# Moving bank 7's work among the ten steps of an attention head

## The chip, the core and the metric

The kernel runs on one core of a Trainium2 chip. Its engines have a queue each and meet only through semaphores: PE (TensorE, matmuls), DVE (VectorE), ACT (ScalarE), POOL (GpSimd), and SP, which issues most transfers. The metric is the device time of one execution in microseconds, the median of the runs. All data are float32, and each product is formed from high and low halves, as three matmuls.

## The reference, cut to what matters

```python
def q_block(args):                       # one block of 128 queries, all heads
    qn_i, qr_i, i = args
    sc = (einsum('bqhd,bkhd->bhqk', qn_i, k_nope)
          + einsum('bqhr,bkr->bhqk', qr_i, k_rope)).astype(float32) * scale
    q_chunk = (i * Q_BLOCK + arange(Q_BLOCK)) // CHUNK
    mask = key_chunk[None, :] <= q_chunk[:, None]      # causal by chunks of 64
    sc = where(mask[None, None], sc, neg)
    p = softmax(sc, axis=-1)
    return einsum('bhqk,bkhd->bqhd', p, v)
...
x = x + (g_a * (attn @ w_o_attn) + g_b * sgu) @ w_out
x = x + hier_moe(rmsnorm(x))
return rmsnorm(x)
```

There are 1024 tokens, 8 heads, 96 columns of a query (64 plain, 32 rotary) and 64 of a value. Everything outside the attention heads is the same in both kernels.

## The kernel before

The stages run one after another: norm and transpose, latent projections, attention by heads (about 103 to 266 us of the span), the gMLP units, the gated mix, the output projection with the router, 35 blocks of experts, and the final norm. PE is given work without a break where that can be had, and the orders of PE, DVE and ACT are written out by hand, each in a loop of its own over the heads `h` and over `NC` = 10 steps `n`.

A step handles one chunk: the probabilities of two query tiles (a pair `m` = 0 to 3) against 256 keys (`c` = 0 to `m`), so steps 0; 1, 2; 3, 4, 5; and 6 to 9 belong to the four pairs. In a step:

- PE (L764 to L785) transposes the chunk's probabilities (`prob_transposes`, L702), multiplies the transposes of two steps ago by the values (`values`, L740), and at steps 0, 1, 3 and 6 computes scores of two query tiles further on (`scores`, the last matmul is L687's mask).
- ACT copies the transposed chunk to its high half (`probs_high`, L1123), and takes the exponentials (`exponent`, L1132).
- DVE takes the row maxima (`row_max`, L1454) and the low half of the chunk (`probs_low`, L1487).

PE's matmuls write to eight banks of PSUM. Scores use banks 0 to 3, transposes 4 and 5, the values 6. **Bank 7** is used by two kinds of work in turn:

- `job(h + 1, j)`, j = 0 to 3: the queries (j = 0, 2: six matmuls) and keys (j = 1, 3: three) of the next head. DVE reads a query job (`q_tmp`, L1445), ACT then copies it to `q_hi` (L1103); ACT reads a key job (`k_hi`, L1105), then DVE (`k_lo`, L1448).
- `spread_sums(g)`, g = 2h or 2h + 1 for half a head: four transposes (L719) that lay the inverse row sums (`inverse_sums`, L1460) over the partitions. DVE's `outputs(g)` (L1479) then reads the bank and scales the output.

Bank 6 holds half a head's output (pairs 0, 1 or 2, 3). When its last `values` is done, ACT copies one part (`outputs`, L1112), DVE adds the other (`halves_added`, L1472), and `o_added` then lets the next half's first `values` begin. `o_ready` counts DVE's `outputs`. An instruction that waits holds back all that stands behind it on its engine.

Of the kernel before, what the change touches and what calls it, by code (L numbers as in the profile page):

```python
# [95 lines left out]
def build(nc, a, out, stop_after=None):  # L96
    base = 16512

    with ExitStack() as ctx:
# [472 lines left out]
        def _(pe):  # L572
# [56 lines left out]
            if "A" in on:  # L629
# [10 lines left out]
                def job(h, j):  # L640

                    hh, hl = h_hi[h % 2], h_lo[h % 2]
                    if j == 0:
                        pe.wait_ge(sem("hw_split"), h + 1)
                    b = job_bank(h, j)
                    if h == 0:
                        if j == 2:
                            pe.wait_ge(sem("v_even"), 2)
                        elif j == 3:
                            pe.wait_ge(sem("q_tmp_ready"), 1)  # L650
                    elif h == 1 and j == 0:
                        pe.wait_ge(sem("v_even"), NT // 2)
                        pe.wait_ge(sem("v_odd"), NT // 2)
                    elif j == 1:
                        pe.wait_ge(sem("q_tmp_ready"), 2 * h + j // 2 + 1)
                    elif j == 0 or h < 2 and j == 2:
                        pe.wait_ge(sem("kv_lo_ready"), 2 * h + j // 2)
                    else:
                        pe.wait_ge(sem("o_ready"), 2 * (h - 1) + j // 3)
                    cs = slice((j // 2) * HALF, (j // 2 + 1) * HALF)  # L660
                    if j in (0, 2):
                        for k in range(2):
                            mm = mm3(pe, ps[:, b, :], (hh[:, k * P:(k + 1) * P], hl[:, k * P:(k + 1) * P]),
                                     (c_hi[:, 1 + k, cs], c_lo[:, 1 + k, cs]), k == 0, k == 1)
                    else:
                        mm = mm3(pe, ps[0:NOPE, b, :], (hh[:, 256:320], hl[:, 256:320]),
                                 (c_hi[:, 0, cs], c_lo[:, 0, cs]), True, True)
                    mm.then_inc(sem("job_done"), 1)
# [38 lines left out]
                def spread_sums(g):  # L707

                    h = g // 2
                    pe.wait_ge(sem("rl_ready"), g + 1)  # L710
                    if g % 2 == 0 and h + 1 < HEADS:
                        pe.wait_ge(sem("q_tmp_ready"), 2 * h + 4)
                    elif g % 2 and h + 2 < HEADS:
                        pe.wait_ge(sem("kv_lo_ready"), 2 * h + 5)
                    else:
                        pe.wait_ge(sem("o_ready"), g)
                        pe.wait_ge(sem("kv_lo_ready"), 2 * HEADS)
                    for i in range(4):
                        mm = pe.transpose(ps[:, 7, i * P:(i + 1) * P],  # L719
                                          rl[:, 4 * g + i:4 * g + i + 1].to_broadcast([P, P]), ident[:, :])  # L720
                    mm.then_inc(sem("sums_spread"), 1)
# [43 lines left out]
                for h in range(HEADS):  # L765
                    s = NT * h
                    ahead = h + 1 < HEADS
                    for n in range(NC):
                        if n == 6 and ahead:
                            scores(s + 8)  # L770
                        elif n in (0, 1, 3):
                            scores(s + 2 + 2 * OF[n][0])
                        if n == 3 and h:
                            spread_sums(2 * h - 1)
                        if n == 6:
                            spread_sums(2 * h)
                        prob_transposes(h, n)
                        if NC * h + n >= 2:
                            values(NC * h + n - 2)
                        if n == 6 and ahead:  # L780
                            scores(s + 9)
                        elif n in (0, 1, 3):
                            scores(s + 3 + 2 * OF[n][0])
                        if n in (0, 1, 4, 7) and ahead:
                            job(h + 1, (0, 1, 4, 7).index(n))  # L785
                values(NC * HEADS - 2)
                values(NC * HEADS - 1)
                spread_sums(2 * HEADS - 1)
# [255 lines left out]
        def _(act):  # L1044
# [52 lines left out]
            if "A" in on:  # L1097
# [52 lines left out]
                for h in range(HEADS):  # L1150
                    s = NT * h
                    ahead = h + 1 < HEADS
                    for n in range(NC):
                        probs_high(h, n)
                        if n == 1 and h:
                            outputs(2 * h - 1)
                        if n == 4:
                            outputs(2 * h)
                            exponent(s + 7)
                        if n in (6, 7) and ahead:  # L1160
                            exponent(s + 2 + n)
                        if n == 0 or n == 1:
                            exponent(s + 2 + 2 * n)
                        if n == 1 and ahead:
                            job_high(h + 1, 1)
                        if n == 0 or n == 1:
                            exponent(s + 3 + 2 * n)
                        if n == 3:
                            exponent(s + 6)
                        if n in (0, 5, 7) and ahead:  # L1170
                            job_high(h + 1, {0: 0, 5: 2, 7: 3}[n])
                outputs(2 * HEADS - 1)
            if "O" in on:
                act.wait_ge(sem("o_ready"), NQ // 4)
# [160 lines left out]
        def _(dve):  # L1335
# [102 lines left out]
            if "A" in on:  # L1438
# [70 lines left out]
                for h in range(HEADS):  # L1509
                    s = NT * h  # L1510
                    ahead = h + 1 < HEADS
                    for n in range(NC):
                        if n == 6 and ahead:
                            row_max(s + 8)
                        elif n in (0, 1, 3):
                            row_max(s + 2 + 2 * OF[n][0])
                        if n == 6:
                            outputs(2 * h)
                        probs_low(h, n)
                        if n == 1 and h:  # L1520
                            halves_added(2 * h - 1)
                        if n == 4:
                            halves_added(2 * h)
                        if n == 3 and h:
                            outputs(2 * h - 1)
                        if n == 6 and ahead:
                            row_max(s + 9)
                        elif n in (0, 1, 3):
                            row_max(s + 3 + 2 * OF[n][0])
                        if n == 2:  # L1530
                            inverse_sums(2 * h)
                        if n == 8:
                            inverse_sums(2 * h + 1)
                        if n in (0, 1, 4, 7) and ahead:
                            job_read(h + 1, (0, 1, 4, 7).index(n))
                halves_added(2 * HEADS - 1)
                outputs(2 * HEADS - 1)
            if "O" in on:
# [472 lines left out]
```

## Time and profile before

| | |
|---|---|
| Median of three runs | 1171.23 us (1167.63 to 1171.6) |
| The profiled execution | 1171.23 us |
| Its span in the trace | 1169.4 us |
| PE busy | 1113.0 us, 95% of the span |
| DVE busy | 724.3 us, 62% |
| ACT busy | 558.6 us, 48% |
| Chain that ended last | PE 81%, DVE 9%, ACT 4%, DMA 3% |

Busy time is the union of the instructions' spans on an engine. Matmuls overlap one another in it, and their ends are modelled, so PE counts as busy through short waits too. The time a group of matmuls takes up is therefore read here from the start of its first to the start of what follows.

### The profile page before, as it was taken

Reading aid. Unit: us, or ns where it says so; the run is one execution under the profiler, and the core shown is the slowest. Engines: PE = TensorE matmul, PEld = TensorE weight load, DVE = VectorE, ACT = ScalarE, POOL = GpSimd, SP = SyncE. Lnnn points to the kernel's source line nnn. Section 1 sums busy time; section 2 is a strip of 40 time slices with the busy share of each in tenths; the row PEclk is TensorE's granted clock in tenths of the full one; section 3 lists DMA queues with packets and bytes.
Section 4 is the critical chain, followed back from the end, with each engine's and each line's share of the span. In section 5 each row is a group of like instructions: output and inputs, shape, how many; then the busy total and the mean of one; then the engine's idle time right before and its main releaser. Section 6 shows DMA issues by size and latency. Waiting matters only on the chain.

```text
span 1169.4 us, 17702 instructions
## 1 busy us (share of the span) xinstructions
PE 1113.0 (95%) x6477; PEld 961.1 (82%) x6477; DVE 724.3 (62%) x939; ACT 558.6 (48%) x737; POOL 390.4 (33%) x269
## 2 busy tenths in 40 slices
PE   4999999999989899999998999969999999999986
PEld 4877888878878788888887788768999999999982
DVE  7867887773165512222223465569888888888846
ACT  6236776762254100000003222238888888888833
POOL 1403222315213133233230000015666666666510
PEclk9989999999999999999999899989999999999998
DMA  8010000012104111211202442468999999999437
GB/s 251 11 29 11 8 6 13 24 50 59 32 10 112 33 42 49 54 50 41 54 28 99 114 160 92 198 237 326 384 391 365 361 351 369 376 377 387 194 151 296
DMA packets 93595, 181.11 MB, mean 155 GB/s; under 512 B 30560, under 2 KB 67936, under 8 KB 80096
## 3 DMA queue, kind: packets, MB, share of 16 engines
q1 hardware_dynamic: 83312, 163.51, 39.5%
q0 software_dynamic: 10224, 16.80, 4.1%
q8 instruction: 39, 0.64, 0.2%
q14 instruction: 20, 0.16, 0.0%
HBM read 173.98 MB, written 26.74 MB: 172 GB/s over the span
## 4 chain that ended last, share of the span: by engine, by line
PE 81%; DVE 9%; ACT 4%; DMA 3%; issue 2%; SPq 1%; POOL 0%; POOLq 0%; ACTq 0%; DVEq 0%
PE ps L384 23%; PE ps L385 22%; PE ps L386 22%; PE ps L965 3%; PE ps L740 3%; PE ps L702 2%; PE ps L894 1%; DVE negm L1454 1%; DVE pt_lo L1487 1%; PE ps L1038 1%; DMA xs<-h_dram,xidx 1%; DVE we_lo L1788 1%; DMA yin<-y_dram 1%; PE ps L985 1%; PE ps L591 1%
## 5 line engine op out<-in xcount | busy, mean ns | idle before, releaser
L1788 DVE TENSOR_TENSOR we_lo<-raw_e,we_hi 128x2048 fp32r<-128x2048 f32 x105 | 239.9, 2287 | 35.5 <-ACT we_hi L1268 35.3
L1268 ACT ACTIVATE we_hi<-raw_e 128x2048 fp32r<-128x2048 f32 x105 | 200.2, 1908 | 0.0
L384 PE MATMUL ps<-ht_hi,w_hi 128*128 128x512 f32 x432 | 169.8, 393 | 0.5 <-DVE ht_lo L1372 0.4
L386 PE MATMUL ps<-ht_hi,w_lo 128*128 128x512 f32 x432 | 168.3, 389 | 0.0
L385 PE MATMUL ps<-ht_lo,w_hi 128*128 128x512 f32 x432 | 168.2, 389 | 0.0
L384 PE MATMUL ps<-we_hi,xst_hi 128*128 128x256 f32 x560 | 164.0, 293 | 0.0
L386 PE MATMUL ps<-we_hi,xst_lo 128*128 128x256 f32 x560 | 158.3, 283 | 0.0
L385 PE MATMUL ps<-we_lo,xst_hi 128*128 128x256 f32 x560 | 158.2, 283 | 0.0
L378 POOL CAST w_hi<-raw 128x1024 fp32r<-128x1024 f32 x35 | 38.5, 1100 | 283.7 <-PE ps L386 216.3
L1610 DVE TENSOR_TENSOR mix<-ps,mix 128x512 f32<-128x512 f32 x16 | 11.1, 691 | 167.6 <-PE ps L386 167.6
L384 PEld LDWEIGHTS ps<-we_hi,xst_hi 128*128 128x128 f32 x560 | 107.4, 192 | 0.0
L385 PEld LDWEIGHTS ps<-we_lo,xst_hi 128*128 128x128 f32 x560 | 107.2, 191 | 0.0
L386 PEld LDWEIGHTS ps<-we_hi,xst_lo 128*128 128x128 f32 x560 | 107.0, 191 | 0.0
L384 PEld LDWEIGHTS ps<-ht_hi,w_hi 128*128 128x128 f32 x432 | 81.3, 188 | 17.7 <-POOL w_lo L379 0.8
L386 PEld LDWEIGHTS ps<-ht_hi,w_lo 128*128 128x128 f32 x432 | 81.1, 188 | 16.9
L385 PEld LDWEIGHTS ps<-ht_lo,w_hi 128*128 128x128 f32 x432 | 81.2, 188 | 16.7 <-issue 0.2
L379 POOL TENSOR_TENSOR w_lo<-raw,w_hi 128x1024 fp32r<-128x1024 f32 x35 | 85.9, 2456 | 2.8
L1206 ACT ACTIVATE mix<-ps 128x512 f32<-128x512 f32 x16 | 8.7, 597 | 146.4 <-PE ps L386 146.4
L1958 POOL DMA_INDIRECT y_dram<-y,ycol x35 | 38.5, 1099 | 104.5 <-ACT y L1287 98.3
L1939 POOL COPY xcol<-xidx 128x1 uint32 (+1 forms) x32 | 71.7, 2242 | 3.2 <-PE ps L965 2.6
L1950 POOL COPY ycol<-yidx 128x1 uint32 (+1 forms) x35 | 61.1, 1746 | 0.0
L1487 DVE TENSOR_TENSOR pt_lo<-ps,pt_hi 128x512 fp32r<-128x512 f32 (+1 forms) x80 | 50.4, 630 | 16.9 <-ACT pt_hi L1123 16.7
(307 smaller groups left out, 2507.0 us busy)
## 6 DMA issues: line engine op xcount, KB each, us to landing
raw_e<-in_w_exp_gate_dram SPq DMA_DIRECT2D x35, 1024.0 KB, 8.3
raw_e<-in_w_exp_up_dram SPq DMA_DIRECT2D x35, 1024.0 KB, 8.5
raw_e<-in_w_exp_down_dram SPq DMA_DIRECT2D x35, 1024.0 KB, 8.9
raw<-in_w_in_dram SPq DMA_DIRECT2D x27, 512.0 KB, 3.9
yin<-y_dram SPq DMA_DIRECT2D x16, 512.0 KB, 9.7
xin<-in_x_dram SPq DMA_DIRECT2D x8, 512.0 KB, 8.0
raw<-in_w_out_dram SPq DMA_DIRECT2D x8, 512.0 KB, 4.1
xre<-in_x_dram SPq DMA_DIRECT2D x8, 512.0 KB, 5.2
```

The lines of the kernel that those rows point to most:

```text
L378: pool_link(pool, pool.tensor_copy(wh[:, :, :], raw[n % 3][:, :, :]))
L379: pool.tensor_tensor(wl[:, :, :], raw[n % 3][:, :, :], wh[:, :, :].bitcast(F32), ALU.subtract).then_inc(sem("w_split"), 1)
L384: pe.matmul(dst, st[0], mv[0], start=first, stop=False)
L385: pe.matmul(dst, st[0], mv[1], start=False, stop=False)
L386: return pe.matmul(dst, st[1], mv[0], start=False, stop=last)
L740: mm = pe.matmul(dst, st, mv, start=j == 0 and part == 0, stop=j == 2 * m + 1 and part == 1)
L1268: act.activation(we_hi[c % 4][:, :], raw_e[c % NS][:, :], ACT.Copy).then_inc(sem("w_hi_ready"), 1)
L1487: dve.tensor_tensor(pt_lo[cc % 4][:, 0:w, :].rearrange("p a b -> p (a b)"), ps[:, 4 + cc % 2, 0:w * P], pt_hi[cc % 4][:, 0:w, :].rearrange ...
L1788: dve.tensor_tensor(we_lo[c % NS][:, :], raw_e[c % NS][:, :], we_hi[c % 4][:, :].bitcast(F32), ALU.subtract).then_inc(sem("w_lo_ready"), 1)
L1939: pool.tensor_copy(xcol[j % 4][:, :], xidx[:, c]).then_inc(sem("xcol_ready"), 1)
L1950: pool.tensor_copy(ycol[j % 2][:, :], yidx[:, c]).then_inc(sem("ycol_ready"), 1)
L1958: pool.indirect_dma_start(y_dram, bass.IndirectOffsetOnAxis(ycol[j % 2][:, :], 0), y[j % 2][:, :], None, bounds_check=last_row, oob_is_err ...
```

## The change

No instruction is added or taken away. Bank 7's order in a head, at steps 0, 1, 3, 4, 6, 7, was: query job, key job, spread of the last half of the head before, query job, spread of this head's first half, key job. Now it is, at steps 0, 1, 2, 4, 5, 7: query job, spread, key job, spread, query job, key job. DVE's reads move with it: `outputs(2h - 1)` from step 3 to 1, `outputs(2h)` from step 6 to 4, right behind `halves_added(2h)`. On ACT both exponentials of the next head's first pair now stand at step 6; the second was at step 7. The semaphores that guard bank 7 are changed to name the new user before.

```diff
@@ job(h, j) on PE
-                    elif j == 1:
+                    elif j == 3 or (h == 1 and j == 1):
                         pe.wait_ge(sem("q_tmp_ready"), 2 * h + j // 2 + 1)
-                    elif j == 0 or h < 2 and j == 2:
-                        pe.wait_ge(sem("kv_lo_ready"), 2 * h + j // 2)
+                    elif j == 0:
+                        pe.wait_ge(sem("kv_lo_ready"), 2 * h)
                     else:
-                        pe.wait_ge(sem("o_ready"), 2 * (h - 1) + j // 3)
+                        pe.wait_ge(sem("o_ready"), 2 * (h - 1) + j // 2)
@@ spread_sums(g) on PE
                     if g % 2 == 0 and h + 1 < HEADS:
-                        pe.wait_ge(sem("q_tmp_ready"), 2 * h + 4)
+                        pe.wait_ge(sem("kv_lo_ready"), 2 * h + 3)
                     elif g % 2 and h + 2 < HEADS:
-                        pe.wait_ge(sem("kv_lo_ready"), 2 * h + 5)
+                        pe.wait_ge(sem("q_tmp_ready"), 2 * h + 5)
@@ the steps on PE
-                        if n == 3 and h:
-                            spread_sums(2 * h - 1)
-                        if n == 6:
-                            spread_sums(2 * h)
                         prob_transposes(h, n)
+                        if n == 5 and ahead:
+                            job(h + 1, 2)
                         if NC * h + n >= 2:
                             values(NC * h + n - 2)
...
-                        if n in (0, 1, 4, 7) and ahead:
-                            job(h + 1, (0, 1, 4, 7).index(n))
+                        if n == 0 and ahead:
+                            job(h + 1, 0)
+                        if n == 1 and h:
+                            spread_sums(2 * h - 1)
+                        if n == 2 and ahead:
+                            job(h + 1, 1)
+                        if n == 4:
+                            spread_sums(2 * h)
+                        if n == 7 and ahead:
+                            job(h + 1, 3)
@@ the steps on ACT
-                        if n in (6, 7) and ahead:
-                            exponent(s + 2 + n)
+                        if n == 6 and ahead:
+                            exponent(s + 8)
+                            exponent(s + 9)
...
-                        if n in (0, 5, 7) and ahead:
-                            job_high(h + 1, {0: 0, 5: 2, 7: 3}[n])
+                        if n in (0, 2, 5, 7) and ahead:
+                            job_high(h + 1, (0, 2, 5, 7).index(n))
@@ the steps on DVE
-                        if n == 6:
-                            outputs(2 * h)
                         probs_low(h, n)
...
-                        if n == 4:
-                            halves_added(2 * h)
-                        if n == 3 and h:
-                            outputs(2 * h - 1)
...
-                        if n == 2:
+                        if n == 3:
                             inverse_sums(2 * h)
...
-                        if n in (0, 1, 4, 7) and ahead:
-                            job_read(h + 1, (0, 1, 4, 7).index(n))
+                        if n == 4:
+                            halves_added(2 * h)
+                            outputs(2 * h)
+                        if n == 1 and h:
+                            outputs(2 * h - 1)
+                        if n in (0, 2, 5, 7) and ahead:
+                            job_read(h + 1, (0, 2, 5, 7).index(n))
```

**First place: PE, steps 4 and 5 of head 1.** The rows begin with the last matmul of step 4's `values`. `c_hi` with `h_hi_115` is the query job of the next head, `rl` the spread, `ident,prob` the transposes. Before:

```order
L740 MATMUL ps<-pt_lo_128,v_c_138 128x128
L384 MATMUL ps<-c_hi,h_hi_115 128x512 [waits o_ready]
L385 MATMUL ps<-c_lo,h_hi_115 128x512
L386 MATMUL ps<-c_hi,h_lo_117 128x512
L384 MATMUL ps<-c_hi,h_hi_115 128x512
L385 MATMUL ps<-c_lo,h_hi_115 128x512
L386 MATMUL ps<-c_hi,h_lo_117 128x512
L702 MATMUL ps<-ident,prob_144 128x128 [waits pt_lo_ready]
L702 MATMUL ps<-ident,prob_145 128x128 x2
L740 MATMUL ps<-pt_hi_125,v_c_138 128x256 [waits o_added,pt_lo_ready,v_split]
```

Now:

```order
L740 MATMUL ps<-pt_lo_128,v_c_138 128x128
L719 MATMUL ps<-ident,rl 128x128 [waits kv_lo_ready,rl_ready]
L719 MATMUL ps<-ident,rl 128x128 x3
L702 MATMUL ps<-ident,prob_144 128x128 [waits pt_lo_ready]
L702 MATMUL ps<-ident,prob_145 128x128 x2
L384 MATMUL ps<-c_hi,h_hi_115 128x512 [waits o_ready]
L385 MATMUL ps<-c_lo,h_hi_115 128x512
L386 MATMUL ps<-c_hi,h_lo_117 128x512
L384 MATMUL ps<-c_hi,h_hi_115 128x512
L385 MATMUL ps<-c_lo,h_hi_115 128x512
L386 MATMUL ps<-c_hi,h_lo_117 128x512
L740 MATMUL ps<-pt_hi_125,v_c_138 128x256 [waits o_added,pt_lo_ready,v_split]
```

The spread came in front of the transposes, and the query job went from in front of them to behind them. The count that its `o_ready` wait asks for is now one higher: DVE's `outputs` of the spread just above it.

**Second place: DVE, steps 3 to 5 of the same head.** `negm` is a row maximum, `rl` the inverse sums; `o_t` waiting for `o_copied` is `halves_added`, `o_t` waiting for `sums_spread` is `outputs`. Before:

```order
L1460 RECIPROCAL rl<-lsum 128x4 [waits exp_done]
L1454 TENSOR_REDUCE negm<-ps 128x1 [waits s_done]
L1487 TENSOR_TENSOR pt_lo_131<-ps,pt_hi_127 128x512 [waits pt_hi_ready]
L1479 TENSOR_TENSOR o_t<-ps,o_t 64x512 [waits sums_spread,o_added]
L1454 TENSOR_REDUCE negm<-ps 128x1 [waits s_done]
L1487 TENSOR_TENSOR pt_lo_128<-ps,pt_hi_124 128x512 [waits pt_hi_ready]
L1472 TENSOR_TENSOR o_t<-ps,o_t 64x512 [waits o_copied]
L1445 TENSOR_TENSOR q_tmp<-ps,tab_q 128x512 [waits q_lo_ready,job_done]
```

Now:

```order
L1458 TENSOR_REDUCE negm<-ps 128x1 [waits s_done]
L1491 TENSOR_TENSOR pt_lo_131<-ps,pt_hi_127 128x512 [waits pt_hi_ready]
L1458 TENSOR_REDUCE negm<-ps 128x1 [waits s_done]
L1464 RECIPROCAL rl<-lsum 128x4 [waits exp_done]
L1491 TENSOR_TENSOR pt_lo_128<-ps,pt_hi_124 128x512 [waits pt_hi_ready]
L1476 TENSOR_TENSOR o_t<-ps,o_t 64x512 [waits o_copied]
L1483 TENSOR_TENSOR o_t<-ps,o_t 64x512 [waits sums_spread,o_added]
```

The inverse sums stand behind the long row maximum now, and this half's `outputs` behind `halves_added`; the other half's `outputs` left step 3.

**Third place: ACT, steps 6 and 7.** `prob_144` and `prob_145` are the exponentials of the next head's first two tiles. Before:

```order
L1123 ACTIVATE pt_hi_126<-ps 128x512 [waits pv_done,pt_done]
L1132 ACTIVATE prob_144,lsum<-ps,negm 128x128 [waits pt_done,max_ready]
L1123 ACTIVATE pt_hi_127<-ps 128x512 [waits pv_done,pt_done]
L1132 ACTIVATE prob_145,lsum<-ps,negm 128x256 [waits pt_done,max_ready]
L1105 ACTIVATE k_hi_141<-ps 64x512 [waits job_done]
```

Now:

```order
L1129 ACTIVATE pt_hi_126<-ps 128x512 [waits pv_done,pt_done]
L1138 ACTIVATE prob_144,lsum<-ps,negm 128x128 [waits pt_done,max_ready]
L1138 ACTIVATE prob_145,lsum<-ps,negm 128x256 [waits pt_done,max_ready]
L1129 ACTIVATE pt_hi_127<-ps 128x512 [waits pv_done,pt_done]
L1111 ACTIVATE k_hi_141<-ps 64x512 [waits job_done]
```

The high half of step 7's chunk stands behind the second exponential now.

## Rows read from the trace of the kernel before

**Rows 1.** The page's first part: busy time, share, instructions.
```profile
PE 1113.0 (95%) x6477; PEld 961.1 (82%) x6477; DVE 724.3 (62%) x939; ACT 558.6 (48%) x737; POOL 390.4 (33%) x269
```

**Rows 2.** Windows: stretch, length, engines' busy time, PEclk, DMA share, GB/s.
```profile
131.50:152.89 21.39, 21.01 (x146) 18.15 (x147) 17.38 (x29) 15.46 (x35) 5.72 (x6) 1.00 0.05 9
152.89:174.03 21.14, 21.05 (x147) 18.16 (x147) 17.03 (x29) 14.85 (x31) 5.71 (x6) 1.00 0.05 9
...
255.00:260.00 5.00, 3.45 (x30) 3.08 (x29) 4.12 (x6) 3.49 (x8) 0.00 (x0) 1.00 0.00 0
84.00:87.00 3.00, 3.00 (x8) 1.94 (x7) 0.46 (x1) 0.00 (x0) 0.00 (x0) 0.50 0.00 0
```

**Rows 3.** Waits of PE, 103 to 267 us: total, times, longest.
```profile
PE ps L740 <- DVE o_t L1472: 2.9, 5, 1.5
```

**Rows 4.** Timeline, steps 3 to 5 of a head: start, duration, engine, line.
```profile
170.66 0.67 DVE L1479 TENSOR_TENSOR o_t<-ps,o_t 64x512 f32<-64x512 f32 x1
...
171.13 0.63 PE L702 MATMUL ps<-ident,prob 128*128 128x128 f32 x4
171.33 1.23 DVE L1454 TENSOR_REDUCE negm<-ps 128x1 f32<-128x1024 f32 x1
...
172.01 0.45 PE L384 MATMUL ps<-c_hi,h_hi 128*128 128x512 f32 x1
...
172.42 0.59 ACT L1112 ACTIVATE o_t<-ps 64x512 f32<-64x512 f32 x1
172.47 0.68 DVE L1487 TENSOR_TENSOR pt_lo<-ps,pt_hi 128x512 fp32r<-128x512 f32 x1
...
173.18 0.69 DVE L1472 TENSOR_TENSOR o_t<-ps,o_t 64x512 f32<-64x512 f32 x1
...
173.45 0.49 PE L702 MATMUL ps<-ident,prob 128*128 128x128 f32 x3
...
174.03 0.36 PE L740 MATMUL ps<-pt_hi,v_c 128*128 128x256 f32 x1
```

**Rows 5.** Timeline, steps 1 to 3 of the same head.
```profile
165.54 0.43 PE L384 MATMUL ps<-c_hi,h_hi 128*64 128x512 f32 x1
...
166.04 0.94 DVE L1454 TENSOR_REDUCE negm<-ps 128x1 f32<-128x768 f32 x1
...
166.26 0.49 PE L702 MATMUL ps<-ident,prob 128*128 128x128 f32 x3
...
167.00 0.44 PE L384 MATMUL ps<-k_hi,q_hi 128*128 128x512 f32 x1
...
168.31 0.63 PE L719 MATMUL ps<-ident,rl 128*128 128x128 f32 x4
...
168.78 0.38 PE L702 MATMUL ps<-ident,prob 128*128 128x128 f32 x2
...
168.89 0.17 DVE L1460 RECIPROCAL rl<-lsum 128x4 f32<-128x4 f32 x1
```

**Rows 6.** Timeline, steps 6 to 9 of the head before.
```profile
156.12 0.41 DVE L1454 TENSOR_REDUCE negm<-ps 128x1 f32<-128x256 f32 x1
...
156.22 0.60 ACT L1123 ACTIVATE pt_hi<-ps 128x512 fp32r<-128x512 f32 x1 [0.40 <-PE ps L702]
...
156.72 0.47 ACT L1132 ACTIVATE prob<-ps,negm 128x256 f32<-128x256 f32 x1
...
157.32 0.60 ACT L1105 ACTIVATE k_hi<-ps 64x512 fp32r<-64x512 f32 x1
...
158.03 0.38 PE L702 MATMUL ps<-ident,prob 128*128 128x128 f32 x2
```

**Rows 7.** Timeline of the last head, steps 3 to 5; [idle before <- releaser].
```profile
255.47 1.20 DVE L1454 TENSOR_REDUCE negm<-ps 128x1 f32<-128x1024 f32 x1
...
256.09 0.51 PE L702 MATMUL ps<-ident,prob 128*128 128x128 f32 x3
...
258.15 0.36 PE L740 MATMUL ps<-pt_hi,v_c 128*128 128x256 f32 x1 [1.55 <-DVE o_t L1472]
```

More of the change, by code:

```diff
@@ L1159, in _ @@
                             exponent(s + 7)
-                        if n in (6, 7) and ahead:
-                            exponent(s + 2 + n)
+                        if n == 6 and ahead:
+                            exponent(s + 8)
+                            exponent(s + 9)
                         if n == 0 or n == 1:
                             exponent(s + 2 + 2 * n)
-                        if n == 1 and ahead:
-                            job_high(h + 1, 1)
-                        if n == 0 or n == 1:
                             exponent(s + 3 + 2 * n)
```

## The prediction

> **What bounds the kernel now.** I read the page's engine lines first: PE is busy for 95% of the span [rows 1]. What the change can do to the time is what it does to PE, unless another engine becomes the bound. Then I cut the attention stage into heads, from one step 5's `values` to the next [rows 2]. Two heads in a row take 21.39 and 21.14 us. PE is counted busy for 21.0 of each, DVE for about 17.2, ACT for about 15.2. So PE is the bound inside a head, and DVE's sum alone would fit easily. But DVE is in a chain of short steps, and a chain can hold PE up although the sum doesn't.
>
> Next come PE's waits. In the whole stage the only one that counts is the first `values` of a half behind `halves_added`: 2.9 us of counted idleness [rows 3]. Busy time hides a part of it, so I take it from starts. The three transposes of a chunk take 0.25 us where nothing is waited for, the distance to the next start in step 2 being 0.74 for transposes and `values` together, 0.49 of it the `values`. At step 5 the next start is 0.58 behind the transposes [rows 4]: a wait of 0.33. The longer heads are longer by 0.25, which I put down to the same wait, 0.58 there. With four heads at 0.33 and three at 0.58, that is 3.1 us over the seven heads that prepare a next one. This is all that a better order can win there; between those points the matmuls stand start to start.
>
> The last `values` releases show what a semaphore from DVE to PE costs: `halves_added` ends at 173.87 and PE starts at 174.03 [rows 4]. I use 0.15 us for it.
>
> **The change part by part.** Nothing is computed more or less, and no transfer moves: the loads of head weights wait for POOL's split, which stands in its old place. So the sum is only of waits. For each moved piece I place the new order on the clock of the old head, from rows, and ask what comes last. A spread takes 0.47 us of PE (168.31 to 168.78) [rows 5].
>
> *Step 2, the key job behind the spread.* It must wait for DVE's `outputs`, which stands behind the row maximum of 768 columns. PE: scores end at 165.54, spread to 166.01, transposes and `values` (166.26 to 167.00, so 0.74) to 166.75. DVE: the maximum ends at 166.98 [rows 5], `outputs` takes 0.67 [rows 4], so 167.65, and 167.80 with the semaphore. PE stands for 1.05 us. Before, this job ran at 165.54 without a wait. Head 0 has no such spread: six times, 6.3 us.
>
> *Step 4, the spread itself.* It needs the inverse sums, which now stand behind the row maximum of 1024 columns. That starts at 171.33, 0.20 after the scores end, and takes 1.23: to 172.56. The reciprocal takes 0.17 and starts 0.08 before its forerunner ends, as at 168.89, so 172.65, and 172.80 on PE. PE has the transposes and `values` of step 4 until 172.01 [rows 4]. It stands for 0.79 us, seven times: 5.5 us. In the old order that reciprocal was long done.
>
> *Step 5, the query job behind `outputs`.* PE goes on at 172.80: spread to 173.27, transposes to 173.52. DVE from 172.65: low half 0.68, `halves_added` 0.69, `outputs` 0.67 [rows 4], so 174.69, and 174.84 on PE. ACT's copy ends at 173.01 and doesn't decide. PE stands for 1.32 us, seven times: 9.2 us. The `values` behind it then finds its `o_added` long given, so the old waits, 3.1 us, are gone. Queued behind the waiting job are that `values` and the next head's first scores; ACT and DVE run dry behind them, so they make up nothing afterwards.
>
> *Step 9, the exponential moved ahead on ACT.* The maximum it needs ends at 156.53, against 156.22 at which the high half of chunk 7 could start. The exponential with its accumulator read takes 0.60 (156.72 to 157.32) [rows 6]. From 156.57 that is 157.17, the high half to 157.77, the low half, with 0.69 and a gap of 0.04, to 158.50, and 158.65 on PE. The transposes of step 9 need it and stood at 158.03 [rows 6]. A wait of 0.6 us, seven times: 4.2 us.
>
> *The last head* has no job, so nothing waits for bank 7. PE there waits already, 1.55 us of it counted at step 5 [rows 7]. The spread of step 3 moves ahead to where PE waits at step 2, and DVE's `outputs` leaves the place before the maximum that starts at 255.47. I take 0.3 us won at step 5 and 0.5 for the spread that no longer follows it: 0.8 us.
>
> Sum: 6.3 + 5.5 + 9.2 + 4.2 - 3.1 - 0.8 = 22.1 us, or 3.2 us for a head. The profiled execution took 1171.2 us, 1.8 of them outside the span, and it is also the median of the runs. What follows the stage is PE's work again, start to start from its first unit, so nothing behind takes the loss back: **1193 us**.
>
> Bounds. The handovers at steps 2, 4 and 5 don't occur in this trace. Below: if the terms of steps 2 and 9 are covered by slack that my placing doesn't see, 10.5 us go and 1183 remain; if all four are, the change gains 3.9. Above: in the longer heads DVE runs 0.25 us later against PE; that for each of the 27 waits adds 6.7 us, 1200. I take the sum, since the last head is the nearest row for a handover without cover: from the end of its scores to `values`, PE had nothing but DVE's chain to wait for, and started 0.15 after it.
>
> **The rivals.**
>
> *Half of it is covered*: waits in one head swallow each other, for instance because PE's stop at step 2 lets ACT run ahead and the wait of step 9 vanishes. For: after a stop PE finds its inputs ready. Against: each chain above starts from PE's own scores or transposes, so it moves with PE. Steps 4 and 5 alone: 5.5 + 9.2 - 3.9 = 10.8, 1182 us.
>
> *Bank 7 is free in time, and the kernel isn't slower.* At step 4 DVE has lost an `outputs` of 0.67 before the long maximum and could be ahead. The price is then only the gain: the old wait at step 5 goes (3.1) and the last head gives 0.8, so 1167 us. It decides if `outputs(2h)` is done within 0.9 us of step 4's last `values` (spread, transposes and the semaphore). Against it: ACT's copy, 0.59, `halves_added`, 0.69, and `outputs`, 0.67, follow that `values` in a chain of 1.95 us, whatever DVE's lead.
>
> *Chains grow*: the bubbles upset the alternation of ACT and DVE, and the second kind of head loses more: 1200 us, from the bound above.
>
> *The clock falls.* PE would stand for about 3.8 of 24.4 us in a head. In the last head it was busy for 3.45 of 5 us at a granted clock of 1.00, that is 2.4 GHz; the lower level, 0.50 or 1.2 GHz, was granted in the stretch from 84 us, behind a stage's start [rows 2]. If a quarter of seven heads' 145 us of matmuls ran at the lower level, some 36 us would come on top: 1229. The Trainium skill, "TensorE: Matmul & The Clock Gate", section "A second HAM failure mode: psum-queue depth-cycling", says that frequent short pauses between matmul groups that cycle through PSUM banks make the clock swing between the two levels. By that rule this rival would be the likeliest; the row of the last head, where pauses are longer than any I expect, speaks against it, so it keeps a small chance.
>
> **How the numbers follow.** My sum: 0.62, with its own range of 1187 to 1198. Half covered: 0.19. Longer chains: 0.08. Clock: 0.03. Not slower: 0.08, where 1167 lies just inside no change. About 0.5% (6 us) is what a measurement of this kernel can tell from no change. Faster gets 0.03, the same 0.07 (with a part of the half-covered case), slower 0.90. The range reaches over the second case and the third: 1181 to 1201.
>
> **What would show it.** In the profile after, the windows of the seven heads should be 24 to 25 us long; PE should idle before L384 of the query job behind DVE's `outputs`, about 1.3 us each, before the key job about 1.0, before L719 behind the reciprocal about 0.8, and before step 9's transposes about 0.6, while the wait of `values` for `halves_added` is left in the last head alone. Everything behind the stage should be shifted, not stretched. It would be wrong if heads stay near 21 us, if the long wait stands at another place, or if the granted clock leaves 1.00 in the stage.

## The result, and the profile after

The changed kernel takes 1186.64 us (median of 4 runs, 1185.2 to 1188.37), the kernel before 1169.43 on the same chip. The ratio is 1.0163, with a 95% interval of 1.0132 to 1.0194: slower by 15 to 23 us. In the profiled executions the span goes from 1169.4 to 1186.5 us.

Heads first, cut as in [rows 2], from one step 5's `values` to the next. Columns are the stretch, its length, the engines' busy times with counts, the granted clock, and DMA. The changed kernel:

```profile
113.67:138.34 24.67, 22.16 (x148) 18.88 (x147) 17.21 (x28) 15.07 (x32) 5.68 (x6) 0.97 0.04 8
138.34:162.67 24.33, 21.71 (x147) 18.30 (x146) 17.38 (x28) 14.95 (x32) 5.68 (x6) 1.00 0.04 8
162.67:186.79 24.12, 21.59 (x147) 18.26 (x146) 17.23 (x28) 14.94 (x32) 5.66 (x6) 1.00 0.04 7
...
259.50:279.21 19.71, 18.20 (x133) 15.62 (x131) 14.63 (x25) 13.18 (x29) 4.67 (x3) 1.00 0.20 54
```

Two heads in a row were 21.39 and 21.14 us and are 24.33 and 24.12 now: 2.94 and 2.98 us more a head. DVE's and ACT's sums are what they were, within 0.6 us. Nothing is done more, it is only waited more. The last row leads from step 5 of the last head but one to step 5 of the last, which has no next head to prepare; it was 20.20 us (237.95 to 258.15). What follows it up to the stage's end took 6.59 us before and takes 6.15 after:

```profile
258.15:264.74 6.59, 6.28 (x51) 5.93 (x52) 3.90 (x7) 3.01 (x8) 0.14 (x1) 1.00 0.00 0
```

```profile
279.21:285.36 6.15, 5.83 (x47) 5.48 (x48) 3.78 (x7) 2.99 (x8) 0.14 (x1) 1.00 0.00 0
```

PE's waits in the stage, as in [rows 3]: who waits for whom, total, times, longest.

```profile
PE ps L384 <- DVE o_t L1483: 11.9, 13, 1.1
PE ps L719 <- DVE rl L1464: 4.3, 8, 0.7
PE ps L702 <- DVE pt_lo L1491: 1.6, 7, 0.2
PE ps L740 <- DVE o_t L1476: 0.4, 1, 0.4
```

L384 is the head's job, L1483 DVE's `outputs`: 13 times, six key jobs and seven query jobs. The 2.9 us of `values` behind `halves_added` in [rows 3] shrank to one wait in the last head. These totals are idleness as the profile counts it (below: counted us). As before, it is less than the full wait, since busy time includes the modelled tails.

Steps 4 and 5 of one head, which answer to [rows 4]. The timeline has start, duration, engine, line, what is written from what; in brackets idleness before, and who ended it:

```profile
206.35 1.23 DVE L1458 TENSOR_REDUCE negm<-ps 128x1 f32<-128x1024 f32 x1 [0.59 <-PE ps L687]
207.45 0.59 ACT L1118 ACTIVATE o_t<-ps 64x512 f32<-64x512 f32 x1
207.50 0.17 DVE L1464 RECIPROCAL rl<-lsum 128x4 f32<-128x4 f32 x1
207.58 0.66 DVE L1491 TENSOR_TENSOR pt_lo<-ps,pt_hi 128x512 fp32r<-128x512 f32 x1
207.72 0.65 PE L719 MATMUL ps<-ident,rl 128*128 128x128 f32 x4 [0.52 <-DVE rl L1464]
...
208.16 0.68 DVE L1476 TENSOR_TENSOR o_t<-ps,o_t 64x512 f32<-64x512 f32 x1
208.21 0.49 PE L702 MATMUL ps<-ident,prob 128*128 128x128 f32 x3
208.87 0.68 DVE L1483 TENSOR_TENSOR o_t<-ps,o_t 64x512 f32<-64x512 f32 x1
...
209.60 0.50 PE L384 MATMUL ps<-c_hi,h_hi 128*128 128x512 f32 x1 [0.90 <-DVE o_t L1483]
```

DVE idles for 0.59 us before the long maximum: it is not late, it waits for PE's scores. From there it is one unbroken chain of maximum, reciprocal, low half, addition, `outputs`, 3.2 us from 206.35 to 209.55, and PE starts the query job 0.05 after it. PE's transposes that start at 208.21 need 0.25, so the job waited 1.15 us. In every second head it is 1.30.

Step 2 of the same head, and step 9, in the timeline as above:

```profile
200.03 0.96 DVE L1458 TENSOR_REDUCE negm<-ps 128x1 f32<-128x768 f32 x1
...
201.01 0.69 DVE L1483 TENSOR_TENSOR o_t<-ps,o_t 64x512 f32<-64x512 f32 x1
201.76 0.44 PE L384 MATMUL ps<-c_hi,h_hi 128*64 128x512 f32 x1 [0.97 <-DVE o_t L1483]
...
213.84 0.41 DVE L1458 TENSOR_REDUCE negm<-ps 128x1 f32<-128x256 f32 x1
...
214.29 0.48 ACT L1138 ACTIVATE prob<-ps,negm 128x256 f32<-128x256 f32 x1 [0.74 <-DVE negm L1458]
...
214.75 0.59 ACT L1129 ACTIVATE pt_hi<-ps 128x512 fp32r<-128x512 f32 x1
...
215.37 0.69 DVE L1491 TENSOR_TENSOR pt_lo<-ps,pt_hi 128x512 fp32r<-128x512 f32 x1 [1.12 <-ACT pt_hi L1129]
...
216.12 0.33 PE L702 MATMUL ps<-ident,prob 128*128 128x128 f32 x1 [0.22 <-DVE pt_lo L1491]
```

The key job starts at the end of `outputs`. At step 9 the chain runs maximum, exponential, high half, low half, transposes, each behind the one before.

### From the stage to the span

The stage ends with PE's first matmul of the gMLP units, at 264.74 us before:

```profile
264.74 0.48 PE L384 MATMUL ps<-ht_hi,wu_hi 128*128 128x512 f32 x1
```

and at 285.36 after:

```profile
285.36 0.48 PE L384 MATMUL ps<-ht_hi,wu_hi 128*128 128x512 f32 x1
```

That is 20.6 us later, but the span grew by 17.1 only: what follows the stage took 904.7 us before and 901.1 after. The difference lies in the granted clock. Here are about the same 40 us around the output projection's end and the start of the experts, of the kernel before and then of the changed one 21 us later:

```profile
640.00:680.00 40.00, 36.54 (x170) 30.12 (x171) 23.12 (x54) 13.57 (x17) 0.00 (x0) 0.91 0.36 103
755.00:795.00 40.00, 29.97 (x220) 28.09 (x218) 25.21 (x64) 15.95 (x17) 8.10 (x6) 0.87 0.59 217
```

```profile
111.60:115.00 3.40, 3.40 (x13) 2.94 (x11) 1.02 (x2) 0.30 (x1) 0.00 (x0) 0.50 0.00 0
661.00:701.00 40.00, 36.75 (x178) 30.31 (x179) 24.23 (x61) 13.35 (x17) 0.00 (x0) 0.96 0.38 110
776.00:816.00 40.00, 30.05 (x231) 28.37 (x230) 26.86 (x61) 18.83 (x20) 10.65 (x7) 0.91 0.65 239
```

The clock has two levels, so a lower mean is more time at 1.2 GHz: 0.91 and 0.87 before against 0.96 and 0.91 after, in nearly the same work. That is 0.05 and 0.04 of 40 us of work at full speed, 3.6 us in all, that PE had less before. Against it, the changed kernel stood at 0.50, the lower level, in the first row's stretch inside the attention stage. There matmuls of 512 columns start 0.42 to 0.43 apart (111.97, 112.39, 112.82), not 0.23.

Such stretches differ from one execution to the next. What follows the stage is the same work in all 13 kernels of this document, and took 899.4 to 907.5 us in their profiled executions. So a single span says less of an order than the stage does. The experiments are therefore read by their heads, with the ratio beside them.

### The profile page after: what moved, and what is told of

The parts are those of the page before. It is cut to its first block, busy times and chain, and to the rows that moved or that the text cites. A ratio compares the mean times of both kernels' runs of the same rounds, so it can differ in the third digit from the quotient of the medians.

```text
span 1186.5 us, 17702 instructions
## 1 busy us (share of the span) xinstructions
PE 1114.8 (94%) x6477; PEld 960.6 (81%) x6477; DVE 725.3 (61%) x939; ACT 557.6 (47%) x737; POOL 390.6 (33%) x269
## 4 chain that ended last, share of the span: by engine, by line
PE 77%; DVE 12%; ACT 5%; DMA 3%; issue 2%; SPq 1%; POOL 0%; POOLq 0%; ACTq 0%; DVEq 0%
PE ps L384 22%; PE ps L386 22%; PE ps L385 22%; PE ps L971 2%; DVE pt_lo L1491 2%; PE ps L702 2%; DVE negm L1458 2%; PE ps L740 1%; ACT pt_hi L1129 1%; PE ps L900 1%; DMA xs<-h_dram,xidx 1%; DVE o_t L1476 1%; DVE o_t L1483 1%; PE ps L1044 1%; DMA yin<-y_dram 1%
## 5 line engine op out<-in xcount | busy, mean ns | idle before, releaser
L384 PE MATMUL ps<-ht_hi,w_hi 128*128 128x512 f32 x432 | 169.8, 393 | 0.5 <-DVE ht_lo L1376 0.4
L384 PE MATMUL ps<-we_hi,xst_hi 128*128 128x256 f32 x560 | 164.0, 293 | 0.4 <-DVE xst_lo L1795 0.4
L384 PEld LDWEIGHTS ps<-we_hi,xst_hi 128*128 128x128 f32 x560 | 107.4, 192 | 0.7 <-DVE xst_lo L1795 0.6
L384 PEld LDWEIGHTS ps<-ht_hi,w_hi 128*128 128x128 f32 x432 | 81.2, 188 | 17.6 <-POOL w_lo L379 0.8
```

The lines of the kernel that those rows point to most:

```text
L384: pe.matmul(dst, st[0], mv[0], start=first, stop=False)
```

## The experiments

My theory: each moved piece put PE behind a chain on DVE and ACT that starts from PE's own scores, and PE pays what its own work between the two ends doesn't cover. The rivals: DVE as a whole is late and the wait only changes its place; or the waits swallow each other. "The change" below is the changed kernel. "Heads" are the two alternating lengths, 21.39 and 21.14 us before and 24.33 and 24.12 after.

### One part at a time

**ACT's exponential back at step 7**, the rest as changed.

```diff
-                        if n == 6 and ahead:
-                            exponent(s + 8)
-                            exponent(s + 9)
+                        if n in (6, 7) and ahead:
+                            exponent(s + 2 + n)
```

> The changed kernel with one piece undone: ACT takes the second exponential of the next head's first pair at step 7 again. My theory (each moved piece has its own wait, and PE pays it): the wait of step 9's transposes, 0.38 us a head in the changed kernel, vanishes and nothing takes its place, so a head takes 23.8 us instead of 24.2 and the kernel is 2.7 us below the changed one, about 1184. Rival (waits swallow each other): PE's stop at step 5 left slack that hid most of it, or another wait grows, so heads stay at 24.2 us.

Measured 1183.66 us (ratio to before 1.0129, 1.0105 to 1.0154). Its window of a longer head:

```profile
184.40:208.33 23.93, 21.53 (x148) 18.33 (x146) 17.41 (x28) 15.07 (x32) 5.67 (x6) 1.00 0.04 8
```

24.33 us have become 23.93, 0.40 us a head less, as expected, and the transposes' wait for `pt_lo` is no longer among PE's waits. 2.8 us of the change are the exponential's.

**The first half alone**, in the kernel before.

```diff
-                        if n == 3 and h:
-                            spread_sums(2 * h - 1)
...
-                        if n in (0, 1, 4, 7) and ahead:
-                            job(h + 1, (0, 1, 4, 7).index(n))
+                        if n == 1 and h:
+                            spread_sums(2 * h - 1)
+                        if n in (0, 2, 4, 7) and ahead:
+                            job(h + 1, (0, 2, 4, 7).index(n))
```

with DVE's and ACT's reads and the semaphores to match.

> The kernel before with one part of the change alone: the spread of the last half of the head before at step 1, the key job at step 2 behind it, and DVE's outputs of that half at step 1; the rest as before. My theory: the key job waits for DVE's outputs, 0.9 and 1.25 us in turn (mean 1.07, six heads: 6.4 us), but the old wait of step 5's values (3.1 us) goes, since DVE no longer has those outputs before the long row maximum, and the last head wins 0.5: about 3 us over the kernel before, heads of 21.8 us. Rival A (waits swallow each other): no more than 1 us over. Rival B (the gain at step 5 does not come, DVE is as late as before): 6 us over, heads of 22.3.

Measured 1173.15 us (1.0045, 1.0025 to 1.0065), 5.3 us over the kernel before.

```profile
175.78:198.01 22.23, 21.25 (x147) 18.26 (x147) 17.38 (x29) 15.03 (x33) 5.67 (x6) 1.00 0.04 8
198.01:220.01 22.00, 21.19 (x147) 18.23 (x147) 17.05 (x29) 15.20 (x33) 5.67 (x6) 1.00 0.05 9
```

0.85 us a head more. I had expected 0.55: the key job waits as in the change (5.1 us counted in six waits), but of the old wait of step 5's `values` only 0.2 us a head went, not all of it: from start to start it was 0.33 and 0.62 us in turn and is 0.33 and 0.20. The truth lies between my theory (heads of 21.8) and rival B (22.3), nearer to the rival. Taking `outputs` from before the long maximum made DVE earlier by a part of its 0.67 only, for then it stands idle until PE's scores are done (0.58 us before the maximum at 173.08).

**The second half alone**, in the kernel before.

```diff
-                        if n == 6:
-                            spread_sums(2 * h)
                         prob_transposes(h, n)
+                        if n == 5 and ahead:
+                            job(h + 1, 2)
...
+                        if n == 4:
+                            spread_sums(2 * h)
```

with `outputs(2h)` behind `halves_added(2h)` and the inverse sums at step 3.

> The kernel before with the other part alone: the spread of this head's first half at step 4, the query job at step 5 between the transposes and the values, DVE's outputs of that half right behind halves_added, the inverse sums behind the long row maximum. My theory: waits of 0.7 us at L719 and 1.2 us at the query job, 0.25 us more in every second head because DVE's other outputs still stand before the long maximum; minus the old 3.1 us: 7 x 1.9 + 0.8 - 3.1 = 11 us over the kernel before, heads of 22.8 us. With x_first and the 2.7 us of x_act, and 3.1 counted once, that makes the change's whole loss in the stage. Rival (waits swallow each other): 5 us or less over the kernel before.

Measured 1179.3 us (1.0093, 1.0074 to 1.0112).

```profile
181.12:204.14 23.02, 21.23 (x147) 18.20 (x146) 17.33 (x28) 15.07 (x32) 5.71 (x6) 1.00 0.04 8
204.14:226.96 22.82, 21.25 (x147) 18.21 (x146) 17.25 (x28) 15.03 (x32) 5.72 (x6) 1.00 0.05 9
```

1.65 us a head more, as expected. The three parts give 0.40 + 0.85 + 1.65 = 2.90 us, against 2.95 for the whole. They add up: the rival that waits swallow each other falls. The old wait at step 5, which the first part shortens by 0.2 us and the second removes, is counted in both. Without this double count the parts make 3.1, so at most 0.2 us a head are swallowed.

### One chain, or two waits

**The inverse sums back at step 2**, the rest as changed.

```diff
-                        if n == 3:
+                        if n == 2:
                             inverse_sums(2 * h)
```

> The changed kernel with DVE's inverse sums of the first half back at step 2, ahead of the long row maximum. Nothing else. Theory 1 (one chain): the wait of the spread at step 4 (0.68 us) vanishes, but the query job at step 5 waits for DVE's row maximum, low half, halves_added and outputs all the same, so its wait grows from 1.2 to about 1.8 us; only the reciprocal's 0.1 us is won, under 1 us in all, heads stay at 24.1. Theory 2 (my prediction's sum read as independent terms): 0.68 x 7 = 4.8 us less than the changed kernel, heads of 23.5.

Measured 1186.13 us (1.0144, 1.012 to 1.0168), the same as the change. The waits of L719 are gone, and those of the jobs grew by what went:

```profile
PE ps L384 <- DVE o_t L1483: 16.6, 13, 1.8
PE ps L740 <- DVE o_t L1476: 1.1, 1, 1.1
```

```profile
184.98:209.22 24.24, 21.46 (x148) 18.23 (x146) 17.39 (x28) 14.93 (x32) 5.67 (x6) 1.00 0.04 8
```

This head is 0.09 us shorter, of 24.33: no gain that the medians could show, and a part of the reciprocal's 0.17. That is theory 1. A wait of 4.3 counted us in the list was worth 0.6 us (0.09 in each of seven heads), because the next wait on PE hung on the same chain.

### Giving PE cover

**The key job behind step 3's scores**, the rest as changed.

```diff
@@ PE, step 3, between scores and transposes
+                        if n == 3 and ahead:
+                            job(h + 1, 1)
@@ and no longer
-                        if n == 2 and ahead:
-                            job(h + 1, 1)
```

with ACT's read ahead of step 3's high half and DVE's ahead of its low half.

> The changed kernel with the key job (and ACT's and DVE's reads of it) moved on from step 2 to step 3, behind the 1.3 us of scores there. Theory 1 (a handover costs the part of DVE's chain that PE's own work between does not cover): the job's wait, 0.9 to 1.25 us, is covered and vanishes; k_lo on DVE now stands between two row maxima that are far enough apart, so nothing new is late. 6.4 us less than the changed kernel, heads of 23.1 us, about 1180. Theory 2 (DVE as a whole is late, and the wait only moves): the wait turns up again at step 3 or 4, heads stay within 0.3 us of 24.2.

Measured 1184.75 us (1.0147, 1.012 to 1.0174). By the ratios this is 2 us below the change, not 6.4; but the stage tells more:

```profile
135.87:159.08 23.21, 21.56 (x148) 18.23 (x146) 17.21 (x28) 14.81 (x32) 5.69 (x6) 1.00 0.04 8
159.08:182.26 23.18, 21.38 (x147) 18.20 (x146) 17.05 (x28) 14.76 (x32) 5.69 (x6) 1.00 0.04 8
```

The heads are 1.0 us shorter, as theory 1 says, and only seven waits for `outputs` are left of 13. In the profiled execution one stretch at the lower clock fell into two later heads (24.22 and 23.63 us). The stage ends 6.2 us earlier than the change's. What follows it took 903.9 us against 901.1, so 2.8 of the 6.2 are gone again at the end of this profiled execution. The medians are of four runs each, and what they lack to 6.2 stays open.

**The query job behind step 5's `values`**, the rest as changed.

```diff
-                        if n == 5 and ahead:
-                            job(h + 1, 2)
                         if NC * h + n >= 2:
                             values(NC * h + n - 2)
+                        if n == 5 and ahead:
+                            job(h + 1, 2)
```

> The changed kernel with the query job of step 5 behind that step's values, not ahead of them. Theory 1 (cover): the values now wait for halves_added, some 0.55 us, and the job behind them for outputs, 0.1 us, in place of 1.15 to 1.3: 0.55 us a head won, 3.9 in all, heads of 23.6 us. Theory 2 (the handover costs its full chain wherever the job stands): unchanged, 24.2.

Measured 1187.15 us (1.0166, 1.0132 to 1.02), no gain, and heads as in theory 2:

```profile
183.09:207.44 24.35, 21.86 (x147) 18.34 (x147) 17.30 (x29) 14.79 (x33) 5.67 (x6) 1.00 0.04 8
```

Not for its reason, though. PE's waits show what happened:

```profile
PE ps L384 <- DVE o_t L1483: 5.1, 6, 1.0
PE ps L702 <- DVE pt_lo L1491: 5.0, 7, 0.7
PE ps L719 <- DVE rl L1464: 4.3, 8, 0.7
PE ps L740 <- DVE o_t L1476: 2.8, 8, 0.4
```

The seven waits of the query job are gone, and `values` waits 0.3 to 0.4 instead, so the cover worked. But step 9's transposes (L702) now wait 0.7 counted us where the change had 0.2. With the query job later, DVE's read of it and ACT's high half of it stand right ahead of step 6's chunk, and everything behind on ACT, both exponentials and then step 7's chunk, is late by as much. I had followed PE and not the two reads that the job brings with it.

**All three set right**: key job at step 3, query job behind step 5's `values`, exponential at step 7.

> The changed kernel with three of the pieces set right together: the key job behind step 3's scores, the query job behind step 5's values, the second exponential of the next pair at step 7. Alone, the first won 1.0 us a head, the third 0.38; the second won 0.55 at step 5 and lost 0.49 at step 9, where ACT had the query's high half ahead of step 6's chunk and then both exponentials ahead of step 7's. Theory 1 (waits are set by what stands between two points of the chain): with the exponential back the loss at step 9 has no cause, so 24.2 - 1.05 - 0.55 - 0.38 = 22.2 us a head, 14 us less than the changed kernel, about 1174. Theory 2 (DVE's late query read before the row maximum of 128 columns delays step 6 by itself): 0.5 us a head remain at step 9, heads of 22.7.

Measured 1175.85 us (1.0082, 1.0065 to 1.0099).

```profile
177.89:200.40 22.51, 21.63 (x146) 18.35 (x147) 17.06 (x29) 14.65 (x33) 5.70 (x6) 1.00 0.04 8
```

22.51 us, the next head too: between the two expectations. Step 9's wait is gone with the exponential's move, so its growth in the last experiment was ACT's order. But 0.24 us are left a little later, where step 0's transposes in the next head wait. They need the bank that DVE's low half of step 8's chunk reads last:

```profile
207.47 0.67 DVE L1492 TENSOR_TENSOR pt_lo<-ps,pt_hi 128x512 fp32r<-128x512 f32 x1
...
208.29 0.52 PE L702 MATMUL ps<-ident,prob 128*128 128x128 f32 x3
```

That low half stands behind DVE's `k_lo`, which had waited 0.59 us for ACT's `k_hi`. Whether this lateness comes from the query job's reads, as theory 2 has it, no run separates.

### Orders of the kernel before that wait less

The kernel before keeps one wait, at step 5 (0.33 and 0.58 us). **Half's output ahead of the chunk** at step 4, on ACT and DVE:

```diff
+                        if n == 4:
+                            outputs(2 * h)
                         probs_high(h, n)
...
+                        if n == 4:
+                            halves_added(2 * h)
                         probs_low(h, n)
```

> The kernel before, no job or spread moved; at step 4 alone ACT copies the half's output ahead of the chunk's high half and DVE adds it ahead of the chunk's low half, since step 5's values wait for that addition and for nothing of the chunk. Theory 1 (the wait is DVE's order): halves_added starts at the end of the long row maximum in place of 0.7 us later, the wait of 0.33 or 0.58 us vanishes, heads of 20.8 us, 3 us won and half a us in the last head: 1165 where the kernel before has 1168.6. Theory 2: the delayed low half or the delayed exponential of step 4 makes step 6's transposes wait as long; no gain, heads of 21.3.

Measured 1167.13 us (1.0005, 0.9992 to 1.0019): no difference that can be measured. The wait at step 5 is gone in all heads but the last; a new one came:

```profile
PE ps L740 <- DVE o_t L1473: 1.3, 2, 1.1
PE ps L719 <- DVE q_tmp L1446: 1.2, 6, 0.3
```

The spread of step 6 waits for DVE's read of the query job, which the low half had pushed back. Neither theory named this. The two kinds of heads take 21.24 and 21.11 us, 0.15 and 0.03 less than before.

**The next head's first scores ahead of step 5's `values`**, in the kernel before:

```diff
+                        if n == 5 and ahead:
+                            scores(s + 8)
                         if NC * h + n >= 2:
                             values(NC * h + n - 2)
```

> The kernel before, with the next head's first scores (0.33 us on PE) taken ahead of step 5's values; nothing else. Theory 1 (cover): the wait of 0.33 or 0.58 us shrinks by 0.33, so 2.2 us won, heads of 20.8 and 21.0 us. Theory 2: DVE's or ACT's release comes later too, because the scores' wait for the exponential holds the values up; no gain.

Measured 1166.41 us (1.0005, 0.9991 to 1.0019). The heads did shrink, by 0.25 and 0.22 us (I had said 0.33 in both kinds):

```profile
173.72:194.86 21.14, 21.10 (x149) 18.25 (x148) 17.29 (x29) 15.37 (x35) 5.71 (x6) 1.00 0.05 9
194.86:215.78 20.92, 20.92 (x146) 18.17 (x147) 17.01 (x29) 14.93 (x32) 5.70 (x6) 1.00 0.05 10
```

**Both**, with DVE's read of the query job also ahead of the low half:

> The kernel before with the next head's first scores ahead of step 5's values and, at step 4, the half's output copied by ACT and added by DVE ahead of the chunk's halves, and DVE's query read ahead of the chunk's low half too, since in the swap alone the wait moved to the spread of step 6, which needs that read. If each wait is set by the order on DVE alone, step 5's wait and the spread's are both gone and step 6's transposes wait for the low half by 0.15 us at most: heads of 20.8 us, 3 us below the kernel before in the stage. If ACT's late exponential decides, heads of 21.0 to 21.2 and no gain on the cover alone.

Measured 1165.02 us where the kernel before had 1165.87 (0.9991, 0.9974 to 1.0008).

```profile
171.83:192.70 20.87, 20.87 (x150) 18.14 (x148) 17.34 (x29) 14.96 (x33) 5.72 (x6) 1.00 0.05 9
192.70:213.54 20.84, 20.84 (x150) 18.14 (x148) 17.06 (x29) 14.93 (x33) 5.72 (x6) 1.00 0.05 10
```

PE's busy time fills the heads completely, and both kinds have one length: in these heads nothing is waited for. That is 0.4 us less a head than before, and some 2.6 us in the stage. The medians can't tell it from no change. **The other way**, with the spread behind step 6's transposes and `outputs` behind its low half:

> As the last, but DVE's query read stays behind the low half, the spread of step 6 stands behind that step's transposes, and DVE's outputs behind step 6's low half. No wait at step 5 or at the spread; the key job of step 7 waits for DVE's outputs by 0.15 us at most: heads of 20.8 us, 3 us below the kernel before in the stage. If the key job's wait is longer (outputs standing behind a low half that itself waits for ACT), 21.2 us and no gain.

Measured 1166.64 us (1.0009, 0.9994 to 1.0024). Heads alternate between 21.18 and 20.97 us; in every second one the key job of step 7 waits 0.3 us. That lies between the two cases that I had named (20.8, and 21.2 with no gain): some 0.2 us a head are won.

## Why the prediction was right or wrong

The direction, the place and the four waits came as forecast. The time (1186.6) lies in the range of 1181 to 1201, but 6.4 us under the point and 0.4 under the main case's own range (1187 to 1198). Of the 6.4 us, 1.8 lie in the starting point, 1171.2 us then and 1169.4 beside the result. By terms, from starts of matmuls as in the prediction:

| Term | forecast | in the trace after |
|---|---|---|
| Step 2, key job, six times | 6.3 | 0.88 and 1.25 in turn: 6.4 |
| Step 4, spread, seven times | 5.5 | 0.85, then 0.68 six times: 5.0 |
| Step 5, query job, seven times | 9.2 | 1.15 and 1.30 in turn: 8.5 |
| Step 9, transposes, seven times | 4.2 | 0.39: 2.7 |
| The old wait at step 5 | -3.1 | 0.20, then 0.33 and 0.62 in turn, all gone: -3.0 |
| The last head | -0.8 | 20.20 to 19.71 and 6.59 to 6.15: -0.9 |
| Sum of the terms | 21.3 | 18.7 |

With about 1.5 us for the stretch at the lower clock, the terms make 20.2 of the 20.6 us at the stage's end.

- **The sum was added up wrongly.** The prediction writes 22.1, which is what its terms give without the last head's 0.8. Its own terms make 21.3, and 1192.5 us. This is 0.8 of the 6.4 us by which the point lies too high; the sizes of the terms are another 2.6.
- **Step 9 is mis-sized**, 0.6 for 0.39 us. I let the exponential with its accumulator read cost 0.60, from its start to that of ACT's next row in [rows 6], but that row, the copy of the key job, waited for PE's job, whose last matmul starts at 156.90: here the high half follows after 0.46 (214.29 to 214.75). And I used 0.15 us for each handover, the distance I had seen before `values`. In these places transposes, spreads and jobs start 0.05 after DVE (209.55 to 209.60, 216.06 to 216.12). That takes about 0.1 off each of the waits at steps 4, 5 and 9.
- **The terms of steps 4 and 5 are one.** Their sum was placed on one clock and so came out nearly right, but the undone reciprocal shows that neither is worth its own number: remove the first and the second takes it over.
- **"Nothing behind takes the loss back"** can't be read from one pair of executions. 20.6 us arrived at the stage's end and 17.1 at the span's. The 3.5 us are the clock's, by the rows above, and lie inside the 8 us by which the same work behind the stage differs between the profiled executions. The prediction gave the clock no term of this kind, so how near the total came is partly luck.
- **The clock** also left 1.00 inside the stage, which I had named as a sign of being wrong. It did so in one stretch at step 5 of head 0, and not in the heads with the same waits behind it, where it stayed at 1.00. That is about 1.5 us, far from the 36 of the rival. The Trainium skill, "TensorE: Matmul & The Clock Gate", section "A second HAM failure mode: psum-queue depth-cycling", tells of a kernel in which frequent short pauses between matmul groups that cycle through PSUM banks make the clock swing. The trace after doesn't show such a swing: PE pauses for 0.4 to 1.3 us four times in a head of 24, and in six windows of seven, from 138.34 to 279.21, the granted clock is 1.00, that is 2.4 GHz.
- **The rival that half is covered** fell with the sum of the three single parts. **The one that DVE's lead frees bank 7** falls with the timeline: DVE had a lead, and spent it idle (0.59 us) before the maximum that started the chain.

What stays open: how much of the loss between the runs, 17 us by the medians and 19 by the ratio, is order and how much clock. The stage says about 19 without the low-clock stretch; the ratio's interval holds 15 to 23.

## What to carry to other kernels

When work on a shared buffer is reordered, write down for every handover the chain between its two ends on the other engines, with the reads that the moved piece brings along, and compare it with the work the first engine has in between; sums of busy time don't show this, since DVE was busy for 17 of 24 us here and still set the length. Two waits in a list that hang on one chain are one: only shortening the chain, or more cover behind its start, removes them. And judge such an order by the length of a repeated piece in the trace, where 0.2 us show, before the medians, where 2.6 us didn't.

## What the runs showed of the hardware

- Stretches at the lower clock moved between executions of almost the same program: the experts' start at 0.87 before and 0.91 after, and in the attention stage 0.50 from 111.60 to 115.00 after. With the run-to-run scatter of the kernel before (1163.29 to 1170.16 us in 23 runs on one chip) they are enough to hide a real gain of 2.6 us in a stage.
- In the attention stage three of the 13 profiled executions have one such stretch, 3.4 us long: that of the changed kernel, that with the exponential back at step 7 (from 133.90) and that with the key job at step 3 (from 227.40). All three are among the eight orders with moved pieces, none among the five of the old order. Five of the eight have none, among them two whose heads are as long as the changed kernel's (inverse sums back at step 2, query job behind `values`). One execution of each doesn't show whether the waits bring the stretches on.
- A PE instruction that waits for DVE starts 0.05 to 0.06 us after DVE's end in some places and 0.15 after it in others. In the changed kernel it is the first for the spreads of step 4, the jobs behind `outputs` and step 9's transposes, and the second for `values`. But step 0's transposes with all three set right (208.14 to 208.29) and step 6's spread with the half's output ahead of the chunk (173.96 to 174.11) also start 0.15 after. So the kind of instruction doesn't decide; what does is not shown here.
- PE's busy time counts 21.6 us in heads of 24.1, and 20.9 in heads of 20.9 with the same matmuls (both changes to the old order): idleness counted on PE is about three quarters of the time really waited.
